# An expert layer's order of work: blocks of 1024 hidden columns in place of units of 256

**Profile.** One profiled execution on the slowest core, in us unless ns is written; L12 is line 12 of the kernel. 1 busy time (PEld: TensorE's weight loads), 2 busy tenths in 40 slices (PEclk: granted clock), 3 DMA queues, 4 the chain that ended last, 5 costly groups with the idle time before them and its releaser, 6 DMA issues.

```text
span 1463.3 us, 21226 instructions
## 1 busy us (share of the span) xinstructions
PE 1406.3 (96%) x7117; PEld 1186.6 (81%) x7117; DVE 1150.3 (79%) x1190; ACT 932.9 (64%) x966; POOL 165.6 (11%) x288
## 2 busy tenths in 40 slices
PE   7998999989979999999999999999999999999995
PEld 6888999988867887888788788878878887887884
DVE  5775554456778898888989889799888989898895
ACT  5545443334547777777777677777777777776773
POOL 0201000002110110111111111111101101111110
PEclk9999999999989999999999999999999999999998
DMA  9446557523328999999899999999999999999981
GB/s 319 152 133 226 188 181 224 186 87 116 125 92 295 360 366 322 358 366 369 304 366 368 320 356 367 332 341 366 365 319 365 365 321 357 365 368 300 366 290 58
DMA packets 317573, 417.94 MB, mean 286 GB/s; under 512 B 16684, under 2 KB 272788, under 8 KB 317524
## 3 DMA queue, kind: packets, MB, share of 16 engines
q1 hardware_dynamic: 282020, 288.05, 60.9%
q0 software_dynamic: 35504, 129.25, 23.1%
HBM read 416.21 MB, written 1.05 MB: 285 GB/s over the span
## 4 chain that ended last, share of the span: by engine, by line
PE 87%; issue 5%; DVE 4%; ACT 2%; SPq 1%; DMA 1%; POOL 0%; DVEq 0%; POOLq 0%; ACTq 0%
PE pb L1490 38%; PE pb L1507 20%; PE pb L1191 20%; PE pb L1452 2%; ACT s13h L567 2%; PE pb L1497 2%; PE pb L1198 1%; DVE s2l L800 1%; PE pb L1273 1%; PE pb L1255 1%; PE pb L1466 1%; DVE s13l L795 1%; DMA w<-in_w_in 1%; DVE x_sb L1115 0%; DVE x_sb L1005 0%
## 5 line engine op out<-in xcount | busy, mean ns | idle before, releaser
L795 DVE TENSOR_TENSOR s13l<-w,s13h 128x2048 fp32r<-128x2048 f32 x270 | 618.8, 2292 | 191.9 <-ACT s13h L567 191.5
L567 ACT ACTIVATE s13h<-w 128x2048 fp32r<-128x2048 f32 x270 | 517.0, 1915 | 216.4 <-PE pb L1490 139.2
L1490 PE MATMUL pb<-s13h,hT_h 128*128 128x512 f32 x896 | 359.5, 401 | 0.0
L1490 PE MATMUL pb<-s13h,hT_l 128*128 128x512 f32 x896 | 350.3, 391 | 0.0
L1490 PE MATMUL pb<-s13l,hT_h 128*128 128x512 f32 x896 | 349.1, 390 | 0.0
L800 DVE TENSOR_TENSOR s2l<-w,s2h 128x1024 fp32r<-128x1024 f32 x246 | 291.3, 1220 | 5.9 <-ACT s2h L574 5.9
L574 ACT ACTIVATE s2h<-w 128x1024 fp32r<-128x1024 f32 x246 | 248.3, 1048 | 11.5 <-PE pb L1507 11.5
L522 POOL DMA_DIRECT2D w<-in_moe_w x224 | 118.9, 531 | 913.1 <-DVE s2l L800 905.1
L1490 PEld LDWEIGHTS pb<-s13h,hT_l 128*128 128x128 f32 x896 | 168.1, 188 | 37.1
L1490 PEld LDWEIGHTS pb<-s13l,hT_h 128*128 128x128 f32 x896 | 168.7, 188 | 32.5
L1490 PEld LDWEIGHTS pb<-s13h,hT_h 128*128 128x128 f32 x896 | 168.2, 188 | 31.9 <-DVE hT_l L1106 0.2
(11 more groups left out here) (224 smaller groups left out, 1453.6 us busy)
## 6 DMA issues: line engine op xcount, KB each, us to landing
w<-in_moe_w SPq DMA_DIRECT2D x448, 512.0 KB
w<-in_moe_w POOLq DMA_DIRECT2D x224, 512.0 KB, 6.6
w<-in_dense_w SPq DMA_DIRECT2D x40, 512.0 KB
w<-in_w_in SPq DMA_DIRECT2D x16, 1024.0 KB
w<-in_dense_w POOLq DMA_DIRECT2D x21, 512.0 KB, 4.9
w<-in_w_out SPq DMA_DIRECT2D x8, 1024.0 KB
w<-in_dense_w SPq DMA_DIRECT2D x4, 384.0 KB
x_sb<-in_x SPq DMA_DIRECT2D x1, 1024.0 KB, 5.1
```

Source lines behind the costliest of these rows:

```text
L567: nc.scalar.activation(s13h[:, n % 2], w13_wide[n % R13], ACT.Copy).then_inc(w13_hi, 1)
L795: V.tensor_tensor(s13l[:, n % 2], w13_wide[n % R13], s13h[:, n % 2].bitcast(fp32), ALU.subtract).then_inc(w13_lo, 1)
L1490: ins = mm(pb[:, u % 2, :], a[:, x, :], w[:, c % 2, k, :], start=x == 0 and i == 0, stop=x == KD - 1 and i == 2)
```

**Old kernel.**

| what | value |
|---|---|
| time, median of 3 runs | 1464.9 us (1464.04 to 1466.41) |
| span of the profiled execution | 1463.3 us |
| busy: TensorE, VectorE, ScalarE, GpSimd | 1406.3, 1150.3, 932.9, 165.6 us |
| TensorE weight load | 1186.6 us, beside the matmuls |
| one expert step, 1069 to 1195 us: TensorE busy | 124.30 of 126.00 us, granted clock 1.00 |
| the same: VectorE, ScalarE busy | 110.64, 92.10 us |
| the same: DMA | share 1.03, 352 GB/s |
| loads of w1 and w3 of the experts | 448 of 512 KB |
| chain of waits: PE L1490 (up), L1507 (down) | 38%, 20% of the span |

**Reference program.**

```python
def swiglu(t, w1, w3, w2):
    return (jax.nn.silu(t @ w1.astype(t.dtype)) * (t @ w3.astype(t.dtype))) @ w2.astype(t.dtype)

def moe_ffn(h, w_router, w1, w3, w2):
    ...
    top_v, top_i = lax.top_k(logits, TOP_K)
    gate = jax.nn.softmax(top_v, axis=-1)
    combine = jnp.sum(jax.nn.one_hot(top_i, N_EXPERTS, dtype=jnp.float32) * gate[..., None], axis=1)
    out = jnp.zeros_like(t)
    for e in range(N_EXPERTS):          # 8
        out = out + combine[:, e:e + 1].astype(t.dtype) * swiglu(t, w1[e], w3[e], w2[e])
    return out.reshape(B, S, D)
```

**Patch.** The 3584 hidden columns go in three blocks of 1024 and one of 512. In a block of 1024, w1's four chunks come first and then w3's four; a chunk is 256 rows of 1024 columns (in the last block 512 rows of 512), loaded by one DMA of 1 MB with rows of 4 KB in place of two of 512 KB with rows of 1 KB. The results of w1 stand in two PSUM banks and those of w3 in two others; silu, product, transposed copy and transposed subtraction work on 128x512 at a time. The down products of a block stand beside the chunks of the next one, and those of the last four pieces stand behind the gather at the end of the step. The transposed product takes the half of `hT` that also holds the step's output. Numbers of chunks and pieces (28 and 28) and of matmuls are as before.

```diff
-ONEHOT_AT = 5
+BLOCKS = [(0, 1024), (1024, 1024), (2048, 1024), (3072, 512)]
+N13 = 28
+N2 = DFE // P
...
+        w13_pair = [w[:].rearrange("p (k a) w f -> p k (a w f)", a=2) for w in w13]
...
-        m_sil = carve(2 * UF).rearrange("p (q f) -> p q f", q=2)
-        m_g = carve(2 * UF).rearrange("p (q f) -> p q f", q=2)
+        m_sil = carve(1024)
+        m_g = carve(1024)
...
+        def y_half(half):
+            return slice(4 - 4 * half, 8 - 4 * half)
...
-                for c in range(2 * NE):
-                    u, a = c // 2, c % 2
+                for c in range(N13):
+                    B, q = c // 8, c % 8
+                    at_f, wide = BLOCKS[B]
                     n = (W13_MOE + c) % R13
-                    sp.wait_ge(w13_lo, j * (2 * NE) + (W13_MOE + c - R13 + 1))
-                    for k, w in enumerate((moe_w1, moe_w3)):
-                        sp.dma_start(w13[n][:, :, k, :],
-                                     w[0, bass.ds(e, 1), a * KH * P:(a + 1) * KH * P, u * UF:(u + 1) * UF]
-                                     .rearrange("e (k p) f -> p (e k) f", p=P)).then_inc(w13_rdy[n], 16)
+                    sp.wait_ge(w13_lo, j * N13 + (W13_MOE + c - R13 + 1))
+                    parts = wide // 256
+                    w, i = (moe_w1, moe_w3)[q // parts], q % parts
+                    rows = D // parts
+                    sp.dma_start((w13_pair if wide == 1024 else w13_wide)[n],
+                                 w[0, bass.ds(e, 1), i * rows:(i + 1) * rows, at_f:at_f + wide]
+                                 .rearrange("e (k p) f -> p (e k) f", p=P)).then_inc(w13_rdy[n], 32)
...
+                def next13(c):
+                    if c + 2 < N13 or not last:
+                        high13(j, W13_MOE + c + 2)
+                def next2(m):
+                    high2(j, W2_MOE + m + 2)
+                def silu(B, half):
+                    if B < 3 and half == 0:
+                        act.wait_ge(up_ps, j * 6 + (2 * B + 1))
+                    else:
+                        act.wait_ge(s13_used, j * N13 + done13(W13_MOE + 8 * B + (3 if B < 3 else 1)))
+                    c = slice(512 * half, 512 * half + 512)
+                    nc.scalar.activation(m_sil[:, c], pb[:, half, :], ACT.Silu).then_inc(esil_r, 1)
+                def turned_high(B, half):
+                    act.wait_ge(egT_ps, j * 7 + (2 * B + half + 1))
+                    nc.scalar.activation(eT_h[:, 4 * half:4 * half + 4, :], pb[:, 6 + half, :]
+                                         .rearrange("p (b s) -> p b s", b=4), ACT.Copy).then_inc(gTh_r, 1)
                 nc.scalar.activation(spare[:], ident[0:1, 0:1], ACT.Silu)
-                for u in range(NE):
-                    if u < NE - 1 or not last:
-                        high13(j, W13_MOE + 2 * u + 2)
-                    act.wait_ge(s13_used, j * (2 * NE) + done13(W13_MOE + 2 * u + 1))
-                    if u >= 2:
-                        act.wait_ge(eg_r, j * NE + (u - 1))
-                    nc.scalar.activation(m_sil[:, u % 2, :], pb[:, u % 2, 0:UF], ACT.Silu).then_inc(esil_r, 1)
-                    if u < NE - 1 or not last:
-                        high13(j, W13_MOE + 2 * u + 3)
-                    high2(j, W2_MOE + 2 * u)
-                    if u < NE - 1:
-                        high2(j, W2_MOE + 2 * u + 1)
-                    act.wait_ge(egT_ps, j * NE + (u + 1))
-                    nc.scalar.activation(gT_h[:, :, 0:PASS], pb[:, 6, 0:2 * PASS].rearrange("p (b s) -> p b s", b=2),
-                                         ACT.Copy).then_inc(gTh_r, 1)
-                    if u == NE - 1:
-                        high2(j, W2_MOE + 2 * u + 1)
-                    if u == ONEHOT_AT:
+                for c in range(8):
+                    next13(c)
+                    if c == 2 or c == 5:
+                        high2(j, W2_MOE + (c == 5))
+                    if c == 3:
+                        silu(0, 0)
+                        silu(0, 1)
+                for c in range(8):
+                    next13(8 + c)
+                    if c == 0:
+                        turned_high(0, 0)
+                        turned_high(0, 1)
+                    if c == 3:
+                        silu(1, 0)
+                        silu(1, 1)
+                    if c >= 2:
+                        next2(c - 2)
+                    if c == 5:
                         act.wait_ge(ohT_ps, j + 1)
-                        nc.scalar.activation(onehotT, pb[:, 7, 0:NT * P].rearrange("p (t c) -> p t c", t=NT),
+                        nc.scalar.activation(onehotT, pb[:, 6, 0:NT * P].rearrange("p (t c) -> p t c", t=NT),
                                              ACT.Copy).then_inc(ohT_r, 1)
+                next2(6)
+                turned_high(1, 0)
+                next2(7)
+                turned_high(1, 1)
+                for c in range(8):
+                    next13(16 + c)
+                    if c == 3:
+                        silu(2, 0)
+                        silu(2, 1)
+                    if c >= 1:
+                        next2(8 + c - 1)
+                turned_high(2, 0)
+                next2(15)
+                turned_high(2, 1)
+                next13(24)
+                next13(25)
+                silu(3, 0)
+                next2(16)
+                next2(17)
+                next13(26)
+                next2(18)
+                next2(19)
+                next13(27)
+                for m in range(20, 23):
+                    next2(m)
+                turned_high(3, 0)
+                next2(23)
                 if not last:
                     gathered_high(j + 1, 0)
                     gathered_high(j + 1, 1)
-                act.wait_ge(s2_used, j * (2 * NE) + done2(W2_MOE + 2 * NE - 1))
+                next2(24)
+                next2(25)
                 for half in range(2):
-                    nc.scalar.activation(y_h[:, 4 * half:4 * half + 4], pb[:, 4 + half, :]
+                    if half == 0:
+                        act.wait_ge(y_ps, j + 1)
+                    else:
+                        act.wait_ge(s2_used, j * N2 + done2(W2_MOE + N2 - 1))
+                    nc.scalar.activation(y_h[:, y_half(half)], pb[:, 4 + half, :]
                                          .rearrange("p (k c) -> p k c", k=4), ACT.Copy).then_inc(yh_r, 1)
...
+                def next13(c):
+                    if c + 2 < N13 or not last:
+                        low13(j, W13_MOE + c + 2)
+                def next2(m):
+                    low2(j, W2_MOE + m + 2)
+                def product(B, half):
+                    dve.wait_ge(esil_r, j * 7 + (2 * B + half + 1))
+                    if B < 3 and half == 0:
+                        dve.wait_ge(up_ps, j * 6 + (2 * B + 2))
+                    else:
+                        dve.wait_ge(s13_used, j * N13 + done13(W13_MOE + 8 * B + (7 if B < 3 else 3)))
+                    c = slice(512 * half, 512 * half + 512)
+                    V.tensor_tensor(m_g[:, c], m_sil[:, c], pb[:, 2 + half, :], ALU.mult).then_inc(eg_r, 1)
+                def turned_low(B, half):
+                    dve.wait_ge(gTh_r, j * 7 + (2 * B + half + 1))
+                    ks = slice(4 * half, 4 * half + 4)
+                    V.tensor_tensor(eT_l[:, ks, :], pb[:, 6 + half, :].rearrange("p (b s) -> p b s", b=4),
+                                    eT_h[:, ks, :].bitcast(fp32), ALU.subtract).then_inc(egT_r, 1)
+                for c in range(8):
+                    next13(c)
+                    if c == 2 or c == 5:
+                        low2(j, W2_MOE + (c == 5))
+                        add_scattered(j, int(c == 5))
+                product(0, 0)
+                product(0, 1)
+                for c in range(8):
+                    if c == 7:
+                        product(1, 0)
+                        product(1, 1)
+                    next13(8 + c)
+                    if c == 0:
+                        turned_low(0, 0)
+                        turned_low(0, 1)
+                    if c >= 2:
+                        next2(c - 2)
+                next2(6)
+                turned_low(1, 0)
+                next2(7)
+                turned_low(1, 1)
+                for c in range(8):
+                    if c == 7:
+                        product(2, 0)
+                        product(2, 1)
+                    next13(16 + c)
+                    if c >= 1:
+                        next2(8 + c - 1)
+                    if c == 2 and not last:
                         dve.wait_ge(ohT_ps, j + 1)
                         make_onehot(j + 1)
+                turned_low(2, 0)
+                next2(15)
+                turned_low(2, 1)
+                next13(24)
+                next13(25)
+                next2(16)
+                next2(17)
+                next13(26)
+                next2(18)
+                next2(19)
+                product(3, 0)
+                next13(27)
```

(171 more changed lines are left out.)

**Forecast.** TensorE was taken to set the expert layer's time, with new waits on two-slot split buffers: 14.1 us less the old 1.7, 12.4 us a step, over 8 steps +99 us, giving 1564 us, range 1510 to 1594.

**Outcome.** New time over old: 1.0915, so slower.

| | before | after |
|---|---|---|
| time, median | 1465.66 us (1464.04 to 1467.22, 4 runs) | 1600.07 us (1598.03 to 1605.96, 4 runs) |
| ratio | | 1.0915, 95% interval 1.0891 to 1.094 |
| span of the profiled execution | 1463.3 us | 1596.4 us |
| one expert step, first up matmul to the next step's first | 125.9 us | 143.2 us (141.5 once, 145.4 in the first) |
| TensorE idle in such a step | 1.7 us | 14.0 us |

The change costs 134 us. Seven whole steps take 1002.8 us where they took 881.5, and the last one with the end of the kernel 155.0 where it took 142.5; everything ahead of the expert layer is as it was.

What follows compares the result with a forecast made beforehand.

Steps and rivals of the forecast that it cites:

- nothing large to win: Expert layer: matmuls, transposes and weight bytes stay, so only TensorE's idle time, 1.7 us in a step of 126.0, can be saved.
- about 8 us in the first block: First block's eight chunks, without down products: TensorE waits about 8 us for split slots and VectorE's other work.
- 2.4 us at a down product between the second and the third block: Change from second to third block: a down product waits about 2.4 us behind a 2.29 us subtraction.
- 3.7 us at the end of the step: Eight down products with only the gather between them, one behind the next step's chunk: about 3.7 us of waiting.
- four times 1.7: First block: a slot turns around in 7.2 us against 5.5 us a pair of chunks, four times 1.7 us.
- 2.4 for the scatters: First block: the two scatters fill 2.4 us of the turnaround waits.
- 5.4 of VectorE's other work: First block: two w2 subtractions and two residual additions between the chunks, 2 x 1.22 + 4 x 0.75 = 5.4 us.
- the loads of w1 and w3 do not matter: Expert layer's loads: they get longer rows, but TensorE is not waiting for them; no time was put on this.
- 14.1 us, less the old 1.7: 12.4 us a step, 8 steps, +99 us: Expert steps: all new waits together, less the old idle time, counted as added time, 12.4 us a step, +99 us.

**Why the prediction was right in direction and in its main mechanism, and wrong in size.**

**What the change costs, and why.** In the first block of every expert step TensorE multiplies eight chunks of w1 and w3 with no down products beside them. A chunk's split parts have two slots, and a slot is free for the next but one chunk only after 12 matmuls (2.75 us), ScalarE's copy (1.93 us) and VectorE's subtraction (2.30 us): 7.3 us for two chunks in which TensorE has 5.5 us of matmuls of its own. Before, each pair of chunks had a pair of down products beside it, 8.2 us in all. To this come two places where a w2 split that a down product needs stands behind a chunk's split in the queues. TensorE's idle time went from 1.7 to 14.0 us a step, and the step from 125.9 to 143.2 us. That it is the splits is shown by halving their width and changing nothing else (half of each weight buffer is then multiplied as it stood): the kernel took 1458.99 us, the step 125.1 us. That the order in the queues is a part of its own is shown by moving three w2 splits ahead and nothing else: 38 us less. That it is the missing down products beside the chunks is shown on the kernel before: with the down products of four units left out, and the splits of their w2 pieces cut to 8 columns, each of these units took 7.87 us instead of the 5.7 us of its matmuls. There the circle also goes through the unit's product and transposes, 2.79 + 1.93 + 2.29 + 0.42 + 0.44 us.

**Right: nothing large to win.** The prediction said that matmuls, transposes and bytes stay and only 1.7 us of idle time a step could be saved. With halved splits the step was 0.8 us shorter than before the change.

**Right in place, and nearly in size: the waits.** It put about 8 us in the first block, 2.4 us at a down product between the second and the third block, and 3.7 us at the end of the step, 14.1 us in all. A step of the trace has 6.6 us in the first block and at the first transposes, 2.4, 2.7 + 1.2, and 0.9 us in two small waits not named: 13.8 us in waits that the profile names, 14.0 of idle time. The sum came out nearer than its parts, by luck: the first block was put 1.4 us too high, and the small waits at nothing. Nor do the terms given for the first block make 8 us: four times 1.7, less 2.4 for the scatters, and 5.4 of VectorE's other work are 9.8. It also said that VectorE's other work in the first block counts beside the turnaround. With the turnaround all but hidden (the low part's matmuls last) the kernel still took 1575.05 us: in place of five waits for chunks stood three of 1.3, 1.6 and 1.6 us, behind a residual addition, a subtraction and a product that VectorE came to late, so VectorE's queue was the next bound. And with three w2 splits moved ahead in the queues it took 1561.96 us, so that place of the sum was right too.

**Right: the loads of w1 and w3 do not matter.** With their old loads of 512 KB and rows of 1 KB in the new kernel it took 1600.63 us.

**Wrong: the price of a wait.** The step that failed is "14.1 us, less the old 1.7: 12.4 us a step, 8 steps, +99 us". It priced a microsecond of waiting at a microsecond of time and put everything else that a wait does at nothing, without a reason. The idle time did grow by 12.3 us a step, but the step by 17.3. The term that was missing is what a wait costs beyond its idle time, 5 us a step, some 35 us in all; TensorE's busy time shows it, 1441.8 us for the same 7,117 matmuls that took 1406.3. Two parts of it can be read.

The first is the restart. TensorE's timeline around the first wait of a step of the kernel after (start us, us):

```profile
1160.93 0.39 PE L1585 MATMUL pb<-hT_h,gT_h 128*128 128x512 f32 x1
1161.16 0.39 PE L1585 MATMUL pb<-hT_l,gT_h 128*128 128x512 f32 x1
1162.33 0.49 PE L1615 MATMUL pb<-s13h,hT_h 128*128 128x512 f32 x1 [0.78 <-DVE s13l L862]
1162.65 0.39 PE L1615 MATMUL pb<-s13l,hT_h 128*128 128x512 f32 x1
1162.88 0.40 PE L1615 MATMUL pb<-s13h,hT_l 128*128 128x512 f32 x1
```

Matmuls start 0.23 us apart though each lasts 0.39. After the wait the next start comes 1.17 us later, 0.94 more than in a stream, of which the profile calls 0.78 idle; the start after it comes 0.32 us later, not 0.23. So a wait costs 0.25 us on top of its idle time (0.22 to 0.27 at the others that were looked at). A step of the kernel after has eleven of them and one before had two: about 2.3 us more.

The second is the clock. The kernel after around its wait of 2.73 us at the end of a step, in pieces of 2 us, and then a step with a fall and one without (length, busy times, granted clock, DMA share, GB/s):

```profile
1280.00:1282.00 2.00, 0.04 (x1) 0.00 (x0) 2.00 (x2) 1.21 (x2) 0.00 (x0) 1.00 0.86 320
1282.00:1284.00 2.00, 1.23 (x4) 1.00 (x5) 1.85 (x2) 0.17 (x1) 0.53 (x1) 0.79 1.03 418
1284.00:1286.00 2.00, 2.00 (x9) 1.61 (x7) 0.00 (x0) 0.58 (x1) 0.53 (x1) 0.50 1.02 360
1286.00:1288.00 2.00, 2.00 (x11) 1.68 (x10) 1.50 (x2) 1.08 (x3) 0.00 (x0) 0.85 0.96 354
```

```profile
1155.02:1298.22 143.20, 129.22 (x576) 102.62 (x574) 110.25 (x80) 92.05 (x78) 14.84 (x28) 0.99 0.86 308
727.15:868.66 141.51, 127.48 (x576) 101.45 (x574) 110.25 (x80) 91.82 (x78) 14.84 (x28) 1.00 0.87 311
```

TensorE stood idle for 2.73 us, and the granted clock then fell from 1.00 to 0.50, that is from 2.4 to 1.2 GHz, while the matmuls had begun again. The two steps have the same waits; the one with a fall is 1.7 us longer. The trace of the changed kernel has seven such falls in the expert layer, each after the wait of 2.44 or of 2.74 us, two in the first step, none in the step of 141.5 us, one in each other whole step. Before the change the clock stayed at 1.00 through all seven whole steps, with waits of 1.04 and 0.67 us. With the two longest waits cut to 0.29 and 1.05 to 1.36 us by the queue order alone, no fall was left. The Trainium skill, "TensorE: Matmul & The Clock Gate", section "HAM oscillation — how this bites in real kernels", describes how waits for data send TensorE back to the lower clock, so that the next tile starts slowly. This trace agrees in kind, but the waits of the page's example last some 3 to 5 us, and here waits of 2.44 and 2.74 us were followed by a fall in seven cases of fifteen.

Idle time 12.3, restarts about 2.3, clock 1.7 make 16.3 of the 17.3 us. Of the 1.0 us that is left most goes with the waits too, though not traced further: with halved splits, in the same order of work, TensorE was busy for 124.5 us in a step with two waits, and with whole splits for 127.5 us in the step at full clock with eleven, 3.0 us for nine waits. With the two terms that can be read, the prediction's own list would have given 8 x (12.4 + 2.3 + 1.7) = 131 us, beside the 134 measured. The range went 30 us above the forecast, and 36 were missing.

**What to carry to other kernels.**

A buffer with two slots that goes from TensorE through ScalarE and VectorE back to TensorE costs the sum of the three, 7.3 us here, for every two chunks; TensorE needs that much work between, in every stretch of the loop and not on average, so before putting like work together (all up products, then down products) add up each stretch for the circle and for each engine's list. In engines that take their instructions in order, put a split where its reader comes, not where its sort comes: two places were worth 38 us. When you count waits, price each at its idle time plus a restart (0.25 us here), and look whether the longest of them bring the clock down (1.7 us each).

**What the runs showed of the hardware that was not expected.**

- The clock can also fall after waits well under 2.44 us. In the kernel before without four units' down products, with waits of up to 1.95 us in unit after unit of 7.87 us, it fell once in every step of 123.3 us and twice in one of 124.9 us. With the queue order changed and the low part last together no wait in a whole step is over 1.84 us, and it still fell in three of seven. With the queue order alone, and waits of up to 1.7 us 4.7 to 7.4 us apart, it fell in none. What decides between them is not shown.
- Whether a given wait brings a fall varies between steps with the same waits: 141.5 us for the step with none, 143.2 us for those with one. The first step, with two, took 145.4 us, of which 0.6 us is a longer first wait.
- The Trainium skill, "TensorE: Matmul & The Clock Gate", section "Architectural detail: the array is 16× 32×32, not 1× 128×128", calls the queues of ScalarE and VectorE strictly first in, first out; these runs agree: in the kernel after ScalarE had finished the high part of a w2 piece at 1220.55 us, and VectorE, which had begun a chunk's subtraction at 1220.10 us, began that piece's at 1222.30 us, while TensorE stood waiting for it.
- 128x512 evictions are cheaper per element: the product took 680 ns for 512 columns where 256 had taken 416, so 7 products in place of 14 shorten VectorE's list by 14 x 0.416 - 7 x 0.68 = 1.1 us a step. Its busy time in a step, in which the records of neighbours overlap, fell by 0.4 us only (110.64 to 110.25), and beside 12 us of new waiting it is not to be seen.
